# Projecting the prompt's queries already turned, and issuing six small transfers from ScalarE

## The chip, the cores and the metric

The kernel runs on one core of one Trainium2 chip, in float32. The time is the device time of one launch, in microseconds (us). Three runs of the kernel before gave 1217.21, 1217.6 and 1217.3 us, with a median of 1217.3.

## The reference

One step of a hybrid decoder layer, for a prompt of 256 tokens and for 8 sampled sequences of 4 tokens each, with a width of 1024:

```
h = rmsnorm(x) * g1 ; rq, rk, rv, rg, mq, mk, mv = split(h @ w_in)      # seven blocks of 512 columns
ret  = chunked retention of rq, rk, rv (4 heads of 128), gated by silu(rg)
moba = softmax attention of mq over mk, mv (8 heads of 64):
       prompt: causal over its own 256 tokens
       sampled: the best 3 of 8 past blocks of 256 cached tokens, and its own 4 tokens
y = x + concat(ret, moba) @ w_out
y = y + sum over the top 4 of 32 experts of gate * (clamped SwiGLU(rmsnorm(y) * g2 @ w_gate_up + b) @ w_down + b)
out = rmsnorm(y) * gf ; also mk, mv and the new retention states are outputs
```

Each sampled sequence reads 2048 cached keys and values through a page table. The 32 experts' weights are 403 MB of the 501 MB that are moved.

## The kernel before, in words

Each engine has its own program, written out by hand, and waits on semaphores; nothing is reordered. Weights come to TensorE (PE) in float32, so that each matmul of the program stands twice in the records.

**The queues.** SyncE (SP) issues nearly all plain transfers on one queue, in order (line 2246 to 2330): the constants, the input x, the first block of `w_in` in two halves (semaphores `block0_half` and `win_in[0]`), then a block each time one of three buffers `win` is free, then the retention state, the router and the experts' weights. GpSimd (POOL) issues the gathers from the caches on its own queue: 32 units of keys, `k_raw`, of 1 MB each into 4 buffers, then 16 sets of values, then the stores of the retention states (2221 to 2226). Unit 2 of the keys waits for `win_in[0]`; from unit 4 on each waits until VectorE (DVE) has turned the unit four before it. ScalarE (ACT) issues four small transfers of gains at the start, on a third queue.

**The start.** PE runs a matmul of 512 columns and six tiny ones (line 498), then turns the gains, waits for x, and turns x tile by tile. ACT and DVE copy the result to `h_t`, multiplied by the gain. The prompt's tiles are not yet divided by their root mean square there; that factor (`stat[:, 6:8]`) is applied when a projected block is evacuated.

**The projections.** `prompt_part(b, tile)` projects one block of 512 columns for 128 tokens into a bank of the ring A (banks 0 and 1, evacuated by ACT); `sample_part(b)` does it for the 32 sampled tokens. Block 0 is mq. Its sampled queries go to DVE (line 1692) and ACT, which spread them over `qk`; its prompt tiles are evacuated to z and later turned by `slot_transposes(0)`, 12 PE transposes whose result ACT copies to `mq_t`. DVE does not turn the third unit of keys before the sampled queries are copied.

**The keys.** `k_transposes` on DVE turns the 32 units one by one (line 1680); `k_unit` on PE scores them, two units at a time, at places within the projections that the table `K_AT` lists. After the last unit DVE chooses the blocks and ACT takes the exponentials.

**The rest.** The value sets, prompt attention, retention and the output projection follow. In the prompt's softmax a factor `SCALE` multiplies the maximum (1804) and the argument of the exponential (1408, 1413).

**The experts.** Parts of 2 MB, six for an expert, go through a ring of nine slots. SP issues part n+9 when PE has counted `w_used` for part n; parts 0 to 8 are issued by `load_turn` from 2306 to 2336, between the transfers of late constants, of `x_s` (the sampled tokens' x, for the residual), of the biases `b_gate_up` and of `b_down`. The loop takes the experts in 16 pairs.

## Time and profile before

| | |
|---|---|
| median of three runs | 1217.3 us |
| profiled execution | 1219.96 us, of which the span on the core is 1218.1 us |
| PE busy | 1183.7 us (97%) |
| DVE, ACT, POOL busy | 381.8, 240.6, 61.8 us |
| moved | 500.64 MB, mean 411 GB/s |
| chain that ended last | PE 74%, DMA 23% |

The profile shows one execution. A busy share says how much of the span an engine works, not whether it sets the end; a transfer queue that never runs empty can set the end while PE looks busy, and so the stages have to be read apart. 1.9 us of the execution lie around the span.

### The profile page before, as it was taken

To read this page: it belongs to the slowest core of one execution; us is meant where nothing else is said; L and a number is where in the kernel's file an instruction comes from. 1 tells how busy PE (TensorE), PEld (TensorE's weight loads), DVE (VectorE), ACT (ScalarE), POOL (GpSimd) and SP (SyncE) were. 2 spreads that over 40 slices of the span, in tenths; PEclk is the share of its full clock that TensorE was granted. 3 is DMA by queue.
4 is the path that set the end of the run, shared out by engine and by line. 5 is a ranking of instruction groups with operands and counts; after the bars stand their busy time and mean duration, and the time that the engine had idled before them with its cause. 6 is when DMAs were issued, how large, how long until landed. Compare 5 with 4: busy or idle time off the path is not lost.

```text
span 1218.1 us, 17291 instructions
## 1 busy us (share of the span) xinstructions
PE 1183.7 (97%) x7276; PEld 508.2 (42%) x7276; DVE 381.8 (31%) x536; ACT 240.6 (20%) x577; POOL 61.8 (5%) x67
## 2 busy tenths in 40 slices
PE   8999999999999999999999999999999999999996
PEld 5555545545343443434343434434343434343432
DVE  4999975534112122111111111211111111111113
ACT  4111262423011212112110102111111111111112
POOL 3222111310000000000000000000000000000000
PEclk9999999999999999999999999999999999999999
DMA  9999999999999999999999999999999999999996
GB/s 353 412 385 390 363 361 383 381 406 359 414 428 428 428 427 427 429 429 430 426 428 429 430 427 428 430 429 427 428 430 429 429 427 428 429 429 427 428 426 246
DMA packets 50510, 500.64 MB, mean 411 GB/s; under 512 B 5676, under 2 KB 6340, under 8 KB 19364
## 3 DMA queue, kind: packets, MB, share of 16 engines
q1 hardware_dynamic: 42756, 430.28, 84.4%
q0 software_dynamic: 7520, 69.47, 14.1%
q8 instruction: 32, 0.52, 0.2%
q10 hardware_dynamic: 192, 0.28, 0.1%
q14 instruction: 10, 0.08, 0.0%
HBM read 495.29 MB, written 4.72 MB: 410 GB/s over the span
## 4 chain that ended last, share of the span: by engine, by line
PE 74%; DMA 23%; DVE 1%; ACT 1%; issue 0%; SPq 0%; DVEq 0%
PE psum L1066 24%; DMA arena<-w_gate_up 18%; PE psum L1097 14%; PE psum L554 8%; PE psum L959 6%; DMA arena<-w_down 3%; PE psum L979 3%; PE psum L537 3%; PE psum L646 2%; PE psum L965 2%; PE psum L991 2%; PE psum L775 2%; PE psum L998 1%; DMA arena<-w_in 1%; DMA arena<-x_sample 1%; PE psum L473 1%
## 5 line engine op out<-in xcount | busy, mean ns | idle before, releaser
L1066 PE MATMUL psum<-arena 128*64 128x512 f32 x1920 | 421.8, 594 | 12.0 <-DMA arena<-w_gate_up 12.0
L1066 PEld LDWEIGHTS psum<-arena 128*64 128x64 f32 x1920 | 134.9, 137 | 295.3 <-issue 267.2
L2031 DVE TENSOR_SCALAR arena<-psum 128x512 f32<-128x512 f32 x32 | 22.1, 692 | 675.3 <-PE psum L1066 636.3
L1097 PE MATMUL psum<-arena 128*64 128x512 f32 x960 | 212.6, 595 | 0.0
L1246 ACT ACTIVATE arena<-psum 64x512 f32<-64x512 f32 (+6 forms) x193 | 97.9, 510 | 386.0 <-PE psum L1097 170.6
L1680 DVE STREAM_TRANSPOSE arena<-arena 128x2048 f32<-128x2048 f32 x32 | 121.5, 4042 | 1.7 <-DMA arena<-cache_k,arena 1.6
L1097 PEld LDWEIGHTS psum<-arena 128*64 128x64 f32 x960 | 66.2, 136 | 124.3 <-issue 122.5
L554 PE MATMUL psum<-arena 128*128 128x512 f32 x224 | 104.8, 612 | 1.0 <-ACT arena L1246 0.7
L1535 ACT ACTIVATE arena<-arena 128x512 f32<-128x512 f32 x30 | 18.9, 631 | 412.9 <-DVE arena L2031 412.9
L959 PE MATMUL psum<-arena 128*128 128x128 f32 x512 | 76.9, 293 | 0.2 <-DVE arena L1943 0.2
L959 PEld LDWEIGHTS psum<-arena 128*128 128x128 f32 x512 | 66.4, 199 | 16.7 <-issue 12.7
L1246 ACT ACTIVATE arena<-psum,arena 128x128 f32<-128x128 f32 (+2 forms) x162 | 49.2, 404 | 112.5 <-PE psum L554 57.0
L979 PE MATMUL psum<-arena 128*128 128x512 f32 x128 | 63.5, 618 | 0.0
L554 PEld LDWEIGHTS psum<-arena 128*128 128x128 f32 x224 | 40.8, 192 | 50.8 <-issue 48.7
L2054 DVE TENSOR_TENSOR arena<-psum,arena 128x512 f32<-128x512 f32 (+1 forms) x80 | 48.1, 633 | 12.9 <-PE psum L979 12.6
L2185 POOL DMA_INDIRECT arena<-cache_k,arena x32 | 32.4, 1013 | 93.6 <-DVE arena L1680 79.1
L537 PEld LDWEIGHTS psum<-arena 128*32 128x32 f32 x1024 | 27.9, 110 | 14.2 <-issue 7.4
L979 PEld LDWEIGHTS psum<-arena 128*128 128x128 f32 x128 | 21.6, 188 | 29.2 <-issue 23.6
L537 PE MATMUL psum<-arena 128*32 128x128 f32 x1024 | 33.6, 275 | 0.2
L991 PE MATMUL psum<-arena 32*64 32x512 f32 x248 | 33.7, 613 | 0.0
L965 PE MATMUL psum<-arena 32*128 32x128 f32 x256 | 32.4, 329 | 0.0
L646 PE MATMUL psum<-arena 128*32 128x512 f32 x256 | 31.2, 605 | 0.0
(262 smaller groups left out, 690.1 us busy)
## 6 DMA issues: line engine op xcount, KB each, us to landing
arena<-w_gate_up SPq DMA_DIRECT2D x128, 2048.0 KB, 31.5
arena<-w_down SPq DMA_DIRECT2D x60, 2048.0 KB, 32.4
arena<-w_in SPq DMA_DIRECT2D x6, 2048.0 KB, 23.4
arena<-w_down SPq DMA_DIRECT2D x7, 1024.0 KB, 35.7
arena<-w_out SPq DMA_DIRECT2D x2, 2048.0 KB
arena<-w_in SPq DMA_DIRECT2D x2, 1024.0 KB, 11.9
out<-arena POOLq DMA_DIRECT2D x1, 2048.0 KB, 24.4
out<-arena SPq DMA_DIRECT2D x3, 512.0 KB
```

Source lines behind the costliest of these rows:

```text
L537: last = mm(psum[NS * c:NS * (c + 1), bank, P * (n % 4):P * (n % 4 + 1)], qk[:, g, 4 * c + x, :], kt[:, 4 * c + x, :], start=x == 0, stop= ...
L554: last = mm(psum[:, bank, :], h_t[:, k, tile * P:(tile + 1) * P], w[:, k, :], start=k == 0, stop=k == KC - 1)
L646: last = mm(psum[NS * j:NS * (j + 1), bank, :], pt[:, r, s::4], v_raw(n)[:, r, :], start=half == 0 and r < 4, stop=half == 1 and r >= 4, s ...
L959: mm(o, hn[:, tile, cols], sel[:, tile].rearrange("p a b -> p (a b)"), start=tile == 0, stop=False, skip_group_check=True)
L965: last = mm(o, hn[rows, 2, cols], sel[rows, 2].rearrange("p a b -> p (a b)"), start=False, stop=True, skip_group_check=True)
L979: last = mm(psum[:, 3 + half, :], sgt[:, P * tile:P * (tile + 1)], out2[:, 512 * half:512 * (half + 1)], start=True, stop=True)
L991: mm(psum[64 * g:64 * (g + 1), b, :], esel[E * b:E * (b + 1), e, :], bgu[E * b:E * (b + 1), g, :], start=True, stop=False, skip_group_chec ...
L1066: last = mm(psum[64 * g:64 * (g + 1), b, :], xt[:, 2 * kk + m, lhs], gate_slot[slot][:, m, c:c + 512], start=False, stop=kk == 3 and m == ...
L1097: last = mm(psum[64 * g:64 * (g + 1), 2, :], at_sb[:, m, SLOTS * q:SLOTS * (q + 1)], down_slot[slot][:, m, 512 * g:512 * (g + 1)], start=q ...
L1246: return nc.scalar.activation(out, in_, ACT.Copy, scale=scale)
L1680: v.transpose(kt_sb(u).rearrange("p (e b r) -> p r e b", e=16, b=32), k_raw[:, u % 4, :]).then_inc(k_trans, 1)
L2054: v.tensor_tensor(dst, got, dst, ALU.add).then_inc(comb_added, 1)
```

## The change

Block 0 is projected for the prompt with the weights as the stationary operand, so that the result stands turned: for each of four groups of 128 columns (`turned_queries(c, half)`) eight matmuls of 256 columns, the first four of all groups on the first half of the weights. The four results use both banks of ring A and both of ring V. ACT copies them to `mq_t`; z is no longer written for these tiles, and the eight transposes of 128 columns go. The queries are now without the factor of the root mean square, which the softmax takes up (`stat[:, 20:24]`). The sampled queries go to bank 7 and stand between the first halves and the second. The six tiny matmuls and 28 no-operations (`place_loop`) of block 0 go. Units 2 and 3 of the keys wait for `block0_half`. The late constants, `x_s` and the biases are issued by ACT, at two places of its program; SP waits at the first of them for `sum1` instead of `o_norm1`, and else goes on with the weights.

```diff
@@ -404,6 +404,7 @@
+        q_full, q_copied = sem("q_full"), sem("q_copied")
@@ -453,9 +454,9 @@
         V_SETS = PAGES
-        K_AT = {(0, 1): (5,), (1, 0): (2, 7), (1, 1): (5,), (2, 0): (1, 5), (2, 1): (2, 7), (3, 0): (1, 7),
+        K_AT = {(1, 0): (2, 7), (1, 1): (5,), (2, 0): (1, 5), (2, 1): (2, 7), (3, 0): (1, 7),
                 (3, 1): (4,), (4, 0): (0, 6), (4, 1): (4,), (5, 0): (1, 6)}
-        assert 2 * sum(map(len, K_AT.values())) == K_UNITS
+        assert 2 * sum(map(len, K_AT.values())) == K_UNITS - 2
 
@@ -494,8 +495,6 @@
             stay_awake(5, 1)
-            for _ in range(6):
-                mm(psum[:, 5, 0:4], ident, ident[:, 0:4], start=True, stop=True)
             pe.wait_ge(gains_in, 64)
@@ -544,13 +543,11 @@
                 if tile == 0:
-                    pe.wait_ge(*((win_in[b % 3], 16 * (b // 3 + 1)) if b else (block0_half, 16)))
+                    pe.wait_ge(win_in[b % 3], 16 * (b // 3 + 1))
                 w = win[:, b % 3]
                 for k in range(KC):
-                    if b == 0 and tile == 0 and k == 4:
-                        pe.wait_ge(win_in[0], 16)
                     last = mm(psum[:, bank, :], h_t[:, k, tile * P:(tile + 1) * P],
@@ -565,26 +562,48 @@
 
-            def slot_transposes(slot):
+            def slot_transposes(slot, tiles):
 
                 return [transposes(A, [z[0:COLS[tile], slot, tile, c * P:(c + 1) * P] for c in range(4)],
-                                   COLS[tile]) for tile in range(TILES)]
-
-            prompt_part(0, 0)
-            q_bank = A.bank()
-            mark["q_sample"] = (a_full, sample_part(0), q_bank)
-            mq = prompt_part(0, 1)
-            mark["block0"] = (a_full, A.n)
+                                   COLS[tile]) for tile in tiles]
+
+            turned_banks = [ring.banks[(ring.n + i) % 2] for ring in (A, V) for i in range(2)]
+
+            def turned_queries(c, half):
+
+                for k in range(4 * half, 4 * half + 4):
+                    last = mm(psum[:, turned_banks[c], 0:LP], win[:, 0, k, c * P:(c + 1) * P], h_t[:, k, 0:LP],
+                              start=k == 0, stop=k == KC - 1)
+                if half == 1:
+                    (A if c < 2 else V).filled(last)
+
+            pe.wait_ge(block0_half, 16)
+            for c in range(4):
+                turned_queries(c, 0)
+            pe.wait_ge(win_in[0], 16)
+            for k in range(KC):
+                for j in range(4):
+                    last = mm(psum[NS * j:NS * (j + 1), 7, 0:P], h_t[:, k, LP:TOK],
+                              win[:, 0, k, j * P:(j + 1) * P], start=k == 0, stop=k == KC - 1)
+            last.then_inc(q_full, 1)
+            for c in range(4):
+                if c == 3:
+                    k_unit(0)
+                    k_unit(1)
+                    units_done[0] = 2
+                turned_queries(c, 1)
+            mark["block0"] = (d_full, V.n)
+            mark["turned_q"], mark["turned_banks"] = V.n, turned_banks
             prompt_part(1, 0)
             mark["z1"] = [(a_empty, mk)]
-            pe.wait_ge(a_empty, mq)
-            slot_transposes(0)
+            pe.wait_ge(q_copied, 1)
+            slot_transposes(0, (2,))
             prompt_part(2, 0)
             pe.wait_ge(a_empty, mk)
-            mkt = slot_transposes(1)
+            mkt = slot_transposes(1, range(TILES))
             prompt_part(2, 1)
@@ -1350,7 +1369,6 @@
 
-            evacuate_block(z[:, 0])
             act.wait_ge(qt_ready, 1)
@@ -1358,15 +1376,20 @@
             ins.then_inc(qk_ready, 1)
-            evacuate_sample(z[0:NS, 0, 2, :])
-            evacuate_block(z[:, 0], 1)
+            for j in range(4):
+                ins = copy(z[0:NS, 0, 2, P * j:P * (j + 1)], psum[NS * j:NS * (j + 1), 7, 0:P])
+            ins.then_inc(q_copied, 1)
+            for c in range(2):
+                A.wait_full(act)
+                A.emptied(copy(mq_t[:, c, 0:LP], psum[:, A.bank(), 0:LP]))
+            for c in range(2, 4):
+                act.wait_ge(d_full, mark["turned_q"] + c - 3)
+                copy(mq_t[:, c, 0:LP], psum[:, mark["turned_banks"][c], 0:LP]).then_inc(d_empty, 1)
             evacuate_scores(0)
             evacuate_sample(z[0:NS, 1, 2, :])
-            evacuate_t(mq_t, 0)
-            evacuate_t(mq_t, 1)
             evacuate_t(mq_t, 2)
@@ -1406,11 +1429,11 @@
                 ins = nc.scalar.activation(s_prompt[:, b, :], s_prompt[:, b, :], ACT.Exp,
-                                           bias=pm[:, 16 + b:17 + b], scale=SCALE,
+                                           bias=pm[:, 16 + b:17 + b], scale=stat[:, 20:21],
                                            accum_out=pm[:, 32 + b:33 + b])
                 s = s_prompt[:, 8 + 2 * h:10 + 2 * h, :]
-                ins = nc.scalar.activation(s, s, ACT.Exp, bias=pm[:, 24 + h:25 + h], scale=SCALE,
+                ins = nc.scalar.activation(s, s, ACT.Exp, bias=pm[:, 24 + h:25 + h], scale=stat[:, 21:22],
                                            accum_out=pm[:, 40 + h:41 + h])
@@ -1495,12 +1518,25 @@
 
+            act.wait_ge(*mark["o_norm1"])
+            a = table["iota"][0]
+            act.dma_start(at(LT, 448), t["shape_consts"][:, a:a + 448]).then_inc(late_in, 16)
+            a, n = table["ones"]
+            act.dma_start(ones, t["shape_consts"][:, a:a + n]).then_inc(late_in, 16)
+            act.wait_ge(y_zero, 1)
+            act.dma_start(y[0:NS, 2, :], x_s).then_inc(y_s_in, 16)
             root(0, 0)
             scaled(0, 0)
+            act.wait_ge(state_stored, 16)
+            for b in range(2):
+                act.dma_start(bgu[E * b:E * (b + 1)],
+                              t["b_gate_up"][0].rearrange("e (g b c) -> b e g c", g=2, b=2)[b]).then_inc(bias_in, 16)
+            act.wait_ge(moe_zero, 1)
+            act.dma_start(out2[0:E, :], t["b_down"][0]).then_inc(bias_in, 16)
             turned(2, 0, KC)
@@ -1687,9 +1723,11 @@
             k_transposes(1, 2)
-            q_full, q_n, q_bank = mark["q_sample"]
-            dve.wait_ge(q_full, q_n)
-            v.transpose(q_t32, psum[:, q_bank, 0:P]).then_inc(qt_ready, 1)
+            v.tensor_scalar(stat[:, 20:22], stat[:, 6:8], SCALE, None, ALU.mult)
+            v.tensor_scalar(stat[:, 22:24], stat[:, 6:8], -SCALE, None, ALU.mult)
+            V.n += 2
+            dve.wait_ge(q_full, 1)
+            v.transpose(q_t32, psum[:, 7, 0:P]).then_inc(qt_ready, 1)
             dve.wait_ge(qt_ready, 1)
@@ -1801,7 +1839,8 @@
             link(v.reduce_max(pm[:, 8:16], s_prompt[:, 8:24, :].rearrange("p (h b) t -> p h (b t)", h=8), axis=AXX))
-            v.tensor_scalar(pm[:, 16:32], pm[:, 0:16], -SCALE, None, ALU.mult).then_inc(p_bias, 1)
+            v.tensor_scalar(pm[:, 16:24], pm[:, 0:8], stat[:, 22:23], None, ALU.mult)
+            v.tensor_scalar(pm[:, 24:32], pm[:, 8:16], stat[:, 23:24], None, ALU.mult).then_inc(p_bias, 1)
             choose(1)
@@ -2179,7 +2218,7 @@
                 if u == 2:
-                    pool.wait_ge(win_in[0], 16)
+                    pool.wait_ge(block0_half, 16)
                 if u >= 4:
@@ -2308,25 +2347,14 @@
             load_turn(2)
-            sp.wait_ge(*mark["o_norm1"])
-            a = table["iota"][0]
-            sp.dma_start(at(LT, 448), t["shape_consts"][:, a:a + 448]).then_inc(late_in, 16)
-            a, n = table["ones"]
-            sp.dma_start(ones, t["shape_consts"][:, a:a + n]).then_inc(late_in, 16)
-            sp.wait_ge(y_zero, 1)
-            sp.dma_start(y[0:NS, 2, :], x_s).then_inc(y_s_in, 16)
+            sp.wait_ge(*mark["sum1"])
             sp.wait_ge(st2_ready, 1)
             sp.wait_ge(state_stored, 16)
-            for b in range(2):
-                sp.dma_start(bgu[E * b:E * (b + 1)],
-                             t["b_gate_up"][0].rearrange("e (g b c) -> b e g c", g=2, b=2)[b]).then_inc(bias_in, 16)
             load_turn(5)
-            sp.wait_ge(moe_zero, 1)
-            sp.dma_start(out2[0:E, :], t["b_down"][0]).then_inc(bias_in, 16)
             sp.wait_ge(wo_full, 3)
```

PE's program from its start (L487, L498: filling matmuls; L501 to L473: gains and x turned; L554: prompt parts; L520: sampled part; L537: units of keys). Before:

```order
L487 MATMUL psum<-arena 128x512
L498 MATMUL psum<-arena 128x4 x6
L501 MATMUL psum<-arena 128x20
L503 MATMUL psum<-arena 128x4 x2
L473 MATMUL psum<-arena 128x128 x16
L473 MATMUL psum<-arena 128x32 x8
L487 MATMUL psum<-arena 128x512 x2
L554 MATMUL psum<-arena 128x512 x8
L520 MATMUL psum<-arena 32x128 x32
L554 MATMUL psum<-arena 128x512 x6
L537 MATMUL psum<-arena 32x128 x32
```

After (L575: turned queries; L586: sampled part; L536: units of keys; L551: prompt parts of block 1):

```order
L488 MATMUL psum<-arena 128x512
L500 MATMUL psum<-arena 128x20
L502 MATMUL psum<-arena 128x4 x2
L474 MATMUL psum<-arena 128x128 x16
L474 MATMUL psum<-arena 128x32 x8
L488 MATMUL psum<-arena 128x512 x2
L575 MATMUL psum<-arena 128x256 x16
L586 MATMUL psum<-arena 32x128 x32
L575 MATMUL psum<-arena 128x256 x12
L536 MATMUL psum<-arena 32x128 x32
L575 MATMUL psum<-arena 128x256 x4
L551 MATMUL psum<-arena 128x512 x3
```

Sixteen matmuls of 256 columns stand ahead of the sampled part where eight of 512 stood; the tiny ones are gone. SP's queue among the first experts' weights, before:

```order
L2294 DMA arena<-w_gate_up 128x4096 x3
L2313 DMA arena<-shape_consts 128x448
L2315 DMA arena<-shape_consts 128x128
L2317 DMA arena<-x_sample 32x1024
L2294 DMA arena<-w_gate_up 128x4096
L2294 DMA arena<-w_down 128x4096
L2325 DMA arena<-b_gate_up 32x2x512 x2
L2294 DMA arena<-w_down 128x4096
L2329 DMA arena<-b_down 32x1024
L2294 DMA arena<-w_gate_up 128x4096 x3
```

And after:

```order
L2323 DMA arena<-state_ret 128x32x128
L2339 DMA arena<-router_w 128x8x32
L2340 DMA arena<-router_b 128x32
L2343 DMA arena<-x_prompt 128x2x1024
L2333 DMA arena<-w_gate_up 128x4096 x4
L2333 DMA arena<-w_down 128x4096 x2
L2333 DMA arena<-w_gate_up 128x4096 x3
```

The other six stand in ACT's program. The biases, three of them, stand between the work on tile 0 and on the sampled tile of the residual. ACT's program there before (128x4x128: the turned tile 0 copied; 128x1024 next: it scaled; 128x8x32: the turned sampled tile copied; L1481: its squares):

```order
L1246 ACTIVATE arena<-psum 128x4x128
L1246 ACTIVATE arena<-arena 128x1024
L1246 ACTIVATE arena<-psum 128x8x32
L1481 ACTIVATE arena<-arena 128x1024
L1483 ACTIVATE arena<-arena 128x1
```

And after:

```order
L1265 ACTIVATE arena<-psum 128x4x128
L1265 ACTIVATE arena<-arena 128x1024
L1536 DMA arena<-b_gate_up 32x2x512 x2
L1539 DMA arena<-b_down 32x1024
L1265 ACTIVATE arena<-psum 128x8x32
L1504 ACTIVATE arena<-arena 128x1024
```

Only weights are left on SP's queue there, and ACT waits for `state_stored` ahead of the biases.

## Rows read from the trace of the kernel before

**Rows 1.** The page: GB/s in 40 slices of the span.

```profile
GB/s 353 412 385 390 363 361 383 381 406 359 414 428 428 428 427 427 429 429 430 426 428 429 430 427 428 430 429 427 428 430 429 429 427 428 429 429 427 428 426 246
```

**Rows 2.** Chain that ended last, in the experts' loop: start, duration, what.

```profile
297.68 13.88 PE psum L1066 x64
353.69 13.88 PE psum L1066 x64
...
805.55 35.91 DMA arena<-w_gate_up
```

**Rows 3.** Windows: length, busy PE, PEld, DVE, ACT, POOL, then PEclk, DMA share, GB/s.

```profile
134.00:136.00 2.00, 2.00 (x54) 1.56 (x45) 2.00 (x2) 0.76 (x4) 0.00 (x0) 1.00 0.07 29
322.00:324.00 2.00, 2.00 (x12) 0.61 (x10) 0.00 (x0) 0.00 (x0) 0.00 (x0) 1.00 0.70 262
```

**Rows 4.** Timeline of the start: start, duration, engine, line, count [idle before <-releaser].

```profile
6.02 2.56 PE L498 MATMUL psum<-arena 128*128 128x4 f32 x12
15.03 3.60 PE L554 MATMUL psum<-arena 128*128 128x512 f32 x8
18.66 3.87 DVE L1680 STREAM_TRANSPOSE arena<-arena 128x2048 f32<-128x2048 f32 x1
18.90 3.70 PE L554 MATMUL psum<-arena 128*128 128x512 f32 x8 [0.27 <-DMA arena<-w_in]
19.64 1.00 POOL L2185 DMA_INDIRECT arena<-cache_k,arena  x1 [10.98 <-DMA arena<-w_in]
25.87 0.32 DVE L1692 STREAM_TRANSPOSE arena<-psum 128x128 f32<-128x128 f32 x1 [3.34 <-PE psum L520]
26.23 1.59 DVE L1697 COPY arena<-arena 32x32 f32<-32x32 f32 x8
29.38 34.08 DVE L1680 STREAM_TRANSPOSE arena<-arena 128x2048 f32<-128x2048 f32 x9 [1.56 <-DMA arena<-cache_k,arena]
```

**Rows 5.** Transfers issued from 3.0 to 3.5 us: KB each, us to landing.

```profile
arena<-w_in SPq DMA_DIRECT2D x1, 1024.0 KB, 8.4
```

**Rows 6.** Timeline, units of keys on PE and DVE, at 55 and from 139 us.

```profile
55.26 1.95 PE L520 MATMUL psum<-arena 128*32 128x128 f32 x64
...
139.15 3.95 DVE L1680 STREAM_TRANSPOSE arena<-arena 128x2048 f32<-128x2048 f32 x1
143.59 2.22 PE L537 MATMUL psum<-arena 128*32 128x128 f32 x64
```

**Rows 7.** Timeline and a window (columns as in rows 3) around the transposes of block 0.

```profile
59.35 1.06 PE L473 MATMUL psum<-arena 128*128 128x128 f32 x8 [1.55 <-ACT arena L1246]
60.79 3.52 PE L554 MATMUL psum<-arena 128*128 128x512 f32 x4 [0.38 <-ACT arena L1246]
61.00:62.00 1.00, 1.00 (x2) 0.48 (x3) 1.00 (x1) 0.77 (x4) 0.62 (x1) 0.50 1.01 420
```

**Rows 8.** Timeline, the first probabilities and their transposes.

```profile
154.14 0.67 ACT L1246 ACTIVATE arena<-psum,arena 128x512 f32<-128x512 f32 x1
155.54 0.71 PE L473 MATMUL psum<-arena 128*128 128x128 f32 x4
```

**Rows 9.** Timeline, 256 to 274 us.

```profile
256.42 0.50 SPq L2317 DMA_DIRECT2D arena<-x_sample  x1
264.38 1.06 ACT L1481 ACTIVATE arena<-arena 128x1024 f32<-128x1024 f32 x1 [7.24 <-DVE arena L1923]
268.95 1.14 ACT L1246 ACTIVATE arena<-arena 128x1024 f32<-128x1024 f32 x1
270.36 1.34 SPq L2325 DMA_DIRECT2D arena<-b_gate_up  x2
271.13 0.68 DVE L1929 TENSOR_TENSOR arena<-arena 32x512 f32<-32x512 f32 x1 [2.06 <-DMA arena<-x_sample]
272.47 0.68 PE L473 MATMUL psum<-arena 32*128 32x32 f32 x8 [0.76 <-DVE arena L1931]
273.19 0.39 ACT L1246 ACTIVATE arena<-psum 128x256 f32<-128x256 f32 x1 [3.10 <-PE psum L473]
```

## The prediction

> **What bounds the kernel now.** I read the page first, then the experts' part of the chain, then windows of the transfers, then the timeline of the first 60 us. On the page PE is busy for 97% of the span (the table), and from the twelfth slice to the last but one the core moves 426 to 430 GB/s without a dip [rows 1]. Both look like the bound. The chain separates them. PE takes 353.69 - 297.68 = 56.0 us for a pair of experts, while a pair has 12 x 2.10 = 25.2 MB, which at 428 GB/s need 58.8 us [rows 1, 2]. PE is the faster of the two, yet the first nine pairs run at its pace: nine parts are in the ring when it begins, and it gains 2.8 us on them with each pair. At 805 us it first waits 36 us at a stretch for weights [rows 2]. From then on the queue sets the time. The queue has had no gap since the one at 322 us (0.70 busy), and that gap, like one just before it, is there because all nine slots are full until PE frees one [rows 3]. So the end is fixed by the moment at which PE frees the first slots: if PE begins the loop earlier by S, and the first nine parts also come earlier by nearly S, the end comes earlier by S. The gap at 134 us (0.07 busy), where the keys are done and the first values wait for buffers, says that the transfers there follow the engines and can follow an earlier schedule [rows 3]. What counts is thus the time at which PE reaches 297.68.
>
> **The start.** The two tiles of block 0 cost PE the same either way: 16 matmuls of 512 columns or 32 of 256, all 128 rows deep, that is 4 x 3.6 us (eight records are 3.60 [rows 4]) both times. I count nothing for the shorter ones; if the weight loads showed through, a fifth more would be at most 3 us, of which 1.4 ahead of the sampled queries. What changes is the order. Now the sampled queries stand behind 16 short matmuls on the first half of the weights, 6.9 to 7.2 us, and need the second half, which is in use from 18.9 us on. The six tiny matmuls, 2.56 us [rows 4], stood ahead of the gains, and so of everything; their price is 0 if the gains land only when they end and 2.6 if they were long there. PE therefore starts block 0 at 12.4 to 15.0 and finishes the first halves at 19.5 to 22.2. The sampled part takes 1.95 where it stands later [rows 6], and 3.3 us where it stands now (from 18.90 + 3.70 to 25.87 [rows 4]), so DVE gets it between 21.4 and 25.5 instead of at 25.87, and after 0.32 + 1.59 us it is ready for unit 2 of the keys at 23.3 to 27.4 instead of 27.8 [rows 4].
>
> That unit is the second condition. It is issued at 19.64 and waited for until 29.38, 9.7 us later; DVE stood 1.56 us for it [rows 4]. Now it is issued when the first half of the weights is there, which is at 3.07 + 8.4 = 11.5 us [rows 5], 8.1 us earlier. It cannot use all of that, as units 0 and 1 are ahead of it on its queue (unit 1 is used at 18.66) and the second half and block 1 beside it. Its bounds are 11.5 + 9.7 = 21.2 and 18.66 + 9.7 = 28.4. I take 26.9, nearer to the later end, as the transfers are saturated and must bring units 3 to 5 sooner too. From unit 2 on DVE works without a gap (nine units in 34.08 us [rows 4]) until the last, which ends at 143.1 [rows 6]. So the chain of keys moves by D = 29.38 - 26.9 = 2.5 us, with 1.0 (28.4) and 6.1 (23.3) as bounds.
>
> **PE among the keys.** PE gains more than that by itself: about 2 us where the transposes of block 0 stood, since it waited 1.55 us between them for ACT; and 1.7 us behind them, where the granted clock is 0.50, the level of 1.2 GHz, and four records take 3.52 us instead of the 1.8 of rows 4 [rows 7]. But it cannot pass the keys. The last pair of units starts at 143.59 and its second unit 0.95 us later, when DVE has been done for 144.5 - 143.1 = 1.4 us [rows 6]. PE can move by D + 1.4 at most, and does, since its own gain is larger. What it gains beyond becomes waits at `k_unit`. Then ACT comes in: it has exponentials to take that follow DVE's last unit, and frees the bank of block 5 at 154.14 + 0.67, 0.7 us ahead of the transposes at 155.54 [rows 8]. When ACT moves by 2.5 and PE by 3.9, PE waits 0.7 here. PE leaves this stage S = 2.5 + 1.4 - 0.7 = 3.2 us earlier. Between there and 256 us I see no wait of PE that does not move with it.
>
> **The six transfers.** `x_s` is issued at 256.42 behind three parts of weights, and DVE stood 2.06 us until it landed, at 271.1; PE stood 0.76 for what DVE made of it [rows 9]. On ACT's queue nothing is ahead of it. I count the whole 0.8 us; the bounds are 0 and 0.8. The waits and issues at the first place cost nothing: ACT's next work is the squares at 264.38, before which it idles 7.24 us, and the three issues take about 1.4 us by SP's (0.50 for one [rows 9]). At the second place ACT issues three for about 1.8 us (1.34 for two [rows 9]) between 270.1, when the scaling begun at 268.95 ends, and 273.19, when it copies the sampled tile; the cover is 3.1 us. This cover is gone if the store of the states, for which ACT now waits, does not come earlier as PE does; it landed at 270.36 [rows 9]. Weights on SP's queue are issued up to 2.3 us sooner, which is worth nothing, as the queue is full there.
>
> The Trainium skill (DMA: Bandwidth & Descriptors, Queues, rings and completion order) says that SP and ACT each own a row of queues, and that each transfer engine takes packets from the rows in turn. By this `x_s` would land in a few us; the sum stays, as its bound is PE's 0.8. The same rule speaks against the earlier gather: packets of unit 2 would be taken in turn with those of the second half of the weights, and all the rest be late by what the gather gains.
>
> **The sum.** 2.5 + 1.4 - 0.7 + 0.8 = 4.0 us. The profiled execution has a span of 1218.1 and 1219.96 in all, and would come to 1216.0; it is 2.7 us (0.22%) above the median of 1217.3. Taken from the median, the forecast is 1213.3 us, 0.33% less. With the bounds of D and of the 0.8 the gain is 1.7 to 7.6.
>
> **Rivals.** (a) *The keys come hardly earlier.* The transfers are 1.0 busy from 5 us on, so a gather issued 8 us sooner may only trade places with blocks 1 and 2, and unit 3 or 4 becomes the one that DVE waits for. D falls to 1.0 or below and the gain to 1 to 2.4: 1215.7. For it: no gap in the transfers there. Against it: blocks 1 and 2 are wanted late.
> (b) *The clock.* PE now waits for keys where it did not, several us in all. The wait of 1.55 us was followed by a clock of 0.50, which cost 1.7 us [rows 7]. One such stretch late among the keys, with its slack of 1.4 used up, takes 1.7 off: 1215.0. The skill's page TensorE: Matmul & The Clock Gate (HAM oscillation) says as a rule that gaps between bursts throttle the array again and again. The trace agrees in that single wait; by the rule at every stage, two or three stretches would take the whole gain.
> (c) *Both chains move wholly*: gains early, D near 6, gain above 6: 1210.5.
> (d) *Slower: ACT held at the state store.* ACT stands in order, and PE needs its copy of the sampled tile 1.5 us after it is turned. If PE moves by 4 and the store not at all, most of the gain goes. If the store lands later than now, because weights are issued 2.3 us sooner beside it, each further us is lost. At 277 instead of 270.4 PE is 3 us later than now: 1220.3. It decides from a landing at about 274 on.
> (e) *No effect*: PE reaches the loop earlier but the nine parts do not, since the first slices already run at 353 to 412 GB/s and the transfers bring no more [rows 1]. The gap at 134 us speaks against it [rows 3]; it gives 1217 to 1216.
>
> **Chances.** The forecast (gain 2.4 to 6) 0.66; (c) 0.06; (a) and (b) at gains under 2.4 together 0.14; (e) 0.07; (d) 0.07. A difference of 0.2% is about what a measurement here can tell from none: it is 2.4 us. Faster by more: 0.66 + 0.06 = 0.72. Within: 0.14 + 0.07 = 0.21. Slower: 0.07. The range is 1210.6 to 1216.9: its lower end is a gain of 6.7 between the forecast's bounds and its upper end takes in (a), (b) and half of (e).
>
> **What would show it.** DVE's first long row of turned keys begins at 26.9 (now 29.38), and its last unit ends at about 140.6. PE's 1.55 us wait after block 1 is gone and so is the window with clock 0.50; instead PE waits for L1680's successor. The first expert matmul starts at 293.7. `x_s` has no waiter. ACT's wait for the state store is short. The gap at 134 us shrinks by about 2.5 us. I am wrong if the keys start earlier and the loop does not, or if the loop starts earlier and the nine parts are late (no gap after 300 us).

## The result and the profile after

The kernel after takes 1225.87 us (median of six runs, 1224.59 to 1228.27) where the kernel before took 1217.26 (six runs, 1216.35 to 1218.72): ratio 1.0067, with a 95% interval of 1.0057 to 1.0078. It is slower by 8.6 us, and the forecast was 1213.3, with 1216.9 as the upper end of its range. The profiled execution took 1226.76 us, its span is 1225.0.

| | before | after |
|---|---|---|
| profiled execution, span | 1219.96, 1218.1 us | 1226.76, 1225.0 us |
| block 0 begins on PE | 15.03 | 12.21 |
| PE begins on its second half | 18.90 | 23.78 |
| unit 2 of the keys begins on DVE | 29.38 | 29.47 |
| residual and output projection begin (`L775`, after `L794`) | 256.49 | 255.54 |
| turning of the sampled tile | 272.47 | 277.73 |
| loop of the experts begins | 297.6 | 304.6 |
| from there to the end of the span | 920.5 | 920.4 |

The last two rows say where the time is: all of it is lost before the loop, between 268 and 283 us, and PE reached 255 us less than 1 us ahead. Of the page, one row shows it:

```profile
GB/s 358 408 381 399 374 359 372 380 413 310 353 431 427 427 427 429 429 429 429 429 429 428 428 428 428 429 428 429 429 429 428 430 428 428 428 429 430 428 423 251
```

The tenth slice (276 to 306 us) is at 310 where it was at 359, and the eleventh at 353 where it was at 414; from the twelfth on both kernels are at about 428 [rows 1]. Here is PE's timeline (start, duration, engine, line, operation, count, idle before and its releaser), with windows of the profile (busy time of PE, PEld, DVE, ACT, POOL, granted clock, share of the transfers, GB/s) and two rows of DVE, at the start of the kernel after:

```profile
12.21 7.07 PE L575 MATMUL psum<-arena 128*128 128x256 f32 x32
23.78 3.64 PE L586 MATMUL psum<-arena 128*32 128x128 f32 x64 [4.50 <-DMA arena<-w_in]
24.00:26.00 2.00, 2.00 (x44) 1.86 (x40) 0.00 (x0) 0.00 (x0) 0.18 (x1) 0.50 1.01 410
27.49 0.32 DVE L1730 STREAM_TRANSPOSE arena<-psum 128x128 f32<-128x128 f32 x1 [5.08 <-PE psum L586]
29.47 7.75 DVE L1716 STREAM_TRANSPOSE arena<-arena 128x2048 f32<-128x2048 f32 x2
```

Block 0 does start early, at 12.21. Then PE stands 4.50 us for the second half of its weights, which in the kernel before was in use from 18.90 [rows 4]. After that wait the granted clock is 0.50, the level of 1.2 GHz, and the sampled queries take 3.64 us where they take 1.95 at the full clock. DVE gets them at 27.49, not at 25.87 [rows 4], and unit 2 starts where it started before, with its gather there (no wait stands in the last row). Of the forecast's 3.2 us ahead of the six transfers, 0.95 are left at 255 us; with D at zero the forecast's own steps give 1.4 - 0.7 = 0.7.

The second place, ACT, DVE and PE between 256 and 282 us of the kernel after, with a window and, last, issues of transfers (KB each, median us from issue to landing):

```profile
256.06 0.48 ACTq L1527 DMA_DIRECT2D arena<-x_sample  x1
276.39 0.68 DVE L1968 TENSOR_TENSOR arena<-arena 32x512 f32<-32x512 f32 x1 [8.27 <-DMA arena<-x_sample]
276.60 1.34 ACTq L1536 DMA_DIRECT2D arena<-b_gate_up  x2
277.73 1.06 PE L474 MATMUL psum<-arena 32*128 32x32 f32 x8 [6.97 <-DVE arena L1970]
278.72 3.35 PE L794 MATMUL psum<-arena 128*128 128x512 f32 x4
279.58 0.39 ACT L1265 ACTIVATE arena<-psum 128x256 f32<-128x256 f32 x1 [10.44 <-PE psum L474]
276.00:278.00 2.00, 0.27 (x3) 0.27 (x3) 1.61 (x3) 0.00 (x0) 0.00 (x0) 0.50 0.86 320
...
out<-arena POOLq DMA_DIRECT2D x1, 2048.0 KB, 31.5
arena<-x_sample ACTq DMA_DIRECT2D x1, 128.0 KB, 20.3
```

`x_s` comes 20.3 us after its issue (14.7 before), DVE stands 8.27 us for it [2.06 in rows 9] and PE 6.97 [0.76 in rows 9]. The states' store takes 31.5 us instead of 24.4, so ACT, which now waits for it, issues the biases at 276.60 and not at 270.36. And PE goes on at a clock of 0.50: 1.06 for 0.68 us and 3.35 for 1.98 (rows 9 and, for the same records of `L775` in the kernel before, 273.08 to 275.06 us). The account of the loop's start: -0.95 at 255 us, +6.21 of wait, +0.38 +1.37 of clock, together 7.0, which is 304.6 - 297.6.

### The profile page after: what moved, and what is told of

The parts are those of the page before. It is cut to its first block, busy times and chain, and to the rows that moved or that the text cites. A ratio compares the mean times of both kernels' runs of the same rounds, so it can differ in the third digit from the quotient of the medians.

```text
span 1225.0 us, 17318 instructions
## 1 busy us (share of the span) xinstructions
PE 1180.2 (96%) x7288; PEld 510.6 (42%) x7288; DVE 381.8 (31%) x539; ACT 240.7 (20%) x577; POOL 62.5 (5%) x67
## 4 chain that ended last, share of the span: by engine, by line
PE 66%; DMA 24%; DVE 5%; issue 3%; ACT 1%; SPq 0%; ACTq 0%; DVEq 0%
PE psum L1085 24%; DMA arena<-w_gate_up 18%; PE psum L1116 14%; PE psum L978 6%; DVE arena L1716 3%; DMA arena<-w_down 3%; PE psum L998 3%; PE psum L551 3%; PE psum L665 2%; PE psum L984 2%; PE psum L1010 2%; DMA arena<-x_sample 2%; DMA arena<-w_in 2%; PE psum L794 2%; PE psum L1017 1%
## 5 line engine op out<-in xcount | busy, mean ns | idle before, releaser
L1265 ACT ACTIVATE arena<-psum 128x512 f32<-128x512 f32 (+6 forms) x195 | 98.2, 506 | 398.8 <-PE psum L1116 170.6
L1571 ACT ACTIVATE arena<-arena 128x512 f32<-128x512 f32 x30 | 18.9, 631 | 412.9 <-DVE arena L2070 412.9
L551 PE MATMUL psum<-arena 128*128 128x512 f32 x192 | 88.6, 604 | 1.5 <-ACT arena L1265 1.3
L978 PEld LDWEIGHTS psum<-arena 128*128 128x128 f32 x512 | 66.4, 199 | 16.7 <-issue 12.7
L998 PE MATMUL psum<-arena 128*128 128x512 f32 x128 | 63.5, 618 | 0.0
L551 PEld LDWEIGHTS psum<-arena 128*128 128x128 f32 x192 | 34.6, 189 | 42.7 <-issue 42.1
L474 PE MATMUL psum<-arena 128*128 128x128 f32 (+1 forms) x172 | 24.7, 291 | 10.4 <-DVE arena L1970 7.0
L998 PEld LDWEIGHTS psum<-arena 128*128 128x128 f32 x128 | 21.6, 188 | 29.2 <-issue 23.6
L536 PE MATMUL psum<-arena 128*32 128x128 f32 x1024 | 32.5, 275 | 1.1 <-DVE arena L1716 1.0
L536 PEld LDWEIGHTS psum<-arena 128*32 128x32 f32 x1024 | 26.8, 110 | 14.2 <-issue 10.9
## 6 DMA issues: line engine op xcount, KB each, us to landing
arena<-w_gate_up SPq DMA_DIRECT2D x128, 2048.0 KB, 31.5
out<-arena POOLq DMA_DIRECT2D x1, 2048.0 KB, 31.5
```

Of the source, the lines that this page charges most:

```text
L536: last = mm(psum[NS * c:NS * (c + 1), bank, P * (n % 4):P * (n % 4 + 1)], qk[:, g, 4 * c + x, :], kt[:, 4 * c + x, :], start=x == 0, stop= ...
L551: last = mm(psum[:, bank, :], h_t[:, k, tile * P:(tile + 1) * P], w[:, k, :], start=k == 0, stop=k == KC - 1)
L978: mm(o, hn[:, tile, cols], sel[:, tile].rearrange("p a b -> p (a b)"), start=tile == 0, stop=False, skip_group_check=True)
L998: last = mm(psum[:, 3 + half, :], sgt[:, P * tile:P * (tile + 1)], out2[:, 512 * half:512 * (half + 1)], start=True, stop=True)
L1265: return nc.scalar.activation(out, in_, ACT.Copy, scale=scale)
```

## The mechanism: queues are served packet by packet

The profile gives, for a stretch, the packets, the bytes and the share of the transfer engines' time of each queue. q1 is SP's, q0 is POOL's, q10 is ACT's. From 16 to 20 us, the kernel before:

```profile
q1 hardware_dynamic: 607, 1.21, 81.3%
q0 software_dynamic: 58, 0.34, 20.9%
```

and the kernel after:

```profile
q0 software_dynamic: 178, 1.33, 79.9%
q1 hardware_dynamic: 177, 0.34, 22.2%
```

In the kernel after the counts are equal to one packet, and the bytes are not: a packet of a gather has 7.5 KB (1.33 MB / 178), one of `w_in` 1.9 KB. While a gather runs, it takes 80% of the bytes. In the kernel before this stretch belonged to the weights, since unit 2 was issued at 19.64 only [rows 4]; in the kernel after units 2 and 3 were issued at 12.47 and 13.78, into the middle of it.

From 264 to 266 us and, last, from 266 to 270 us, before:

```profile
q0 software_dynamic: 123, 0.50, 65.2%
q1 hardware_dynamic: 118, 0.26, 34.3%
...
q1 hardware_dynamic: 266, 1.13, 79.8%
q0 software_dynamic: 109, 0.38, 25.7%
```

and after, from 266 to 270 us:

```profile
q1 hardware_dynamic: 81, 1.28, 75.7%
q0 software_dynamic: 81, 0.33, 21.2%
q10 hardware_dynamic: 81, 0.04, 3.5%
```

Again equal counts, 81 each: one packet of 0.5 KB on ACT's queue for one of 16 KB of the experts' weights, about 20 a us on each queue. (From 266 us on the counts of the kernel before differ, because its store runs out: 93 packets of it pass from 266 to 268 us and 16 from 268 to 270.) Over the whole execution ACT's queue has 736 packets for 192 before, and 240 in a kernel that puts `x_s` alone there (experiment 2): `x_s` is 48 packets, 32 rows and 16 more. By the same count a late constant of 128 rows is 144. So the last packet of `x_s` is the 336th, and 336 / 20 = 16.8 us; in the kernel after ACT's queue moves none before 258 us and exactly 336 from there to 276. Before, the same small packets stood on SP's own queue and took turns with nothing but the store, about 60 a us on each queue from 264 to 266: in the 8 us from 262 on the store moved 288 packets, after only 172. So the store is late because 16 KB packets of weights moved into the place that the short ones had left on SP's queue. Whether the third queue also holds it by itself isn't shown: no run takes the short packets off SP's queue without putting them on ACT's. The Trainium skill says (DMA: Bandwidth & Descriptors, Queues, rings and completion order) that each transfer engine goes round the queue rows that have work, packet by packet. The trace agrees: 178 and 177, then 81, 81 and 81. The prediction quoted this and did not count packets.

## Experiments

**1. Each half of the change alone.** `turned_only` is the kernel after with the six transfers back on SP as before; `late_only` is the kernel before with the six on ACT:

```diff
+            act.wait_ge(*mark["o_norm1"])
...
+            act.dma_start(ones, t["shape_consts"][:, a:a + n]).then_inc(late_in, 16)
+            act.wait_ge(y_zero, 1)
+            act.dma_start(y[0:NS, 2, :], x_s).then_inc(y_s_in, 16)
...
+            act.wait_ge(state_stored, 16)
...
-            sp.wait_ge(*mark["o_norm1"])
+            sp.wait_ge(*mark["sum1"])
```

> The changed kernel with the six small transfers back on SyncE, at their old places; the turned queries and the earlier gathers stay. Theory (packets in turn): the loss of 8.6 us is made by the late transfers, since in the changed kernel PE is still 0.9 us ahead of the kernel before at 255 us and 7.0 behind at the experts' loop. So 1216 to 1217, loop start near 296.7, x_sample landing near 14.7 us after its issue. Rival (the start did it: the second half of the first block landed 4.9 us later and half clock followed): near 1222 to 1226. The wait for the second half of block 0 (4.5 us) stays under both.

> The kernel before with the six small transfers alone moved to ScalarE, at the two places of the change. Theory: x_sample lands 20 us after its issue instead of 14.7, the state store after 31 instead of 24.4, PE waits about 7 us for the sum of the sampled tile and then runs at half clock; 1224 to 1226. Rival (the start did it): 1217, or up to 0.8 less.

`turned_only`: 1215.59 us (ten runs, 1214.06 to 1219.05) beside 1217.14, ratio 0.999 (0.998 to 1.0). `late_only`: 1226.69 us (four runs, 1224.01 to 1227.0), ratio 1.0074 (1.0057 to 1.0091), `x_s` after 20.4 us, the store after 31.6, the loop at 305.2. The six transfers are the whole loss, 9.5 us, and the turned queries take back about 1. `turned_only` did better than expected: its loop starts at 294.9 (expected 296.7), and PE's wait for the second half, which was to stay at 4.5 us, was 1.55 in its profile (experiment 6).

**2. `x_s` alone on ACT.** `turned_xs_act` is `turned_only` with one of the six on ACT's queue:

```diff
+            act.wait_ge(y_zero, 1)
+            act.dma_start(y[0:NS, 2, :], x_s).then_inc(y_s_in, 16)
...
-            sp.wait_ge(y_zero, 1)
-            sp.dma_start(y[0:NS, 2, :], x_s).then_inc(y_s_in, 16)
```

> As turned_only, but x_sample alone is issued by ScalarE, the other five small transfers stay on SyncE. Theory (packets in turn): 32 packets of 4 KB with nothing ahead of them on their queue; 20 packets a us pass on each queue beside weights, so it lands within 3 to 6 us, DVE does not wait, 0.8 us less than turned_only. Rival (ScalarE's queue is slow beside weights whatever is on it): it lands after some 20 us, PE waits 7 us, 7 us more than turned_only.

1215.1 us (ten runs, 1212.92 to 1217.13), ratio 0.9985 (0.9975 to 0.9994). `x_s` lands 6.6 us after its issue (expected 3 to 6), nobody waits for it, and the store takes 24.1 us. With 48 packets it took 6.6 us and with 336 20.3: 288 packets in 13.7 us are 21 a us, the rate of the counts above. So the prediction's sentence on ACT's queue is right for this kernel and was wrong for the one it spoke of. Its term of 0.8 us is there too: PE is 2.99 us ahead of the kernel before at 255 us and 3.80 at the loop. The loop starts at 293.8, where the forecast had 293.7; experiment 6 says how much of that is luck.

**3. The order on the queue.** `late_xs_first` is `late_only` with `x_s` ahead of the two constants.

```diff
+            act.wait_ge(y_zero, 1)
+            act.dma_start(y[0:NS, 2, :], x_s).then_inc(y_s_in, 16)
             a = table["iota"][0]
...
-            act.wait_ge(y_zero, 1)
-            act.dma_start(y[0:NS, 2, :], x_s).then_inc(y_s_in, 16)
```

> The kernel before with the six late transfers on ACT's queue, but `x_s` issued ahead of the two late constants. By theory A (packets in turn, so what counts is what stands ahead on the same queue) `x_s` lands 5 to 8 us after its issue and DVE waits for nothing. The states' store has the same queues beside it as with the six alone, so it lands about 31 us after its issue, and ACT, which waits for it before it issues the biases and copies the sampled tile, holds PE for 4 to 5 us: loop start at 301 to 303, 1221 to 1223 us, ratio 1.004. Rival: `x_s` was the whole loss; then 1216.5 us and a loop start near 297, with the store in front of no one. Rival: the order on the queue decides nothing; then 1226 as before.

1224.77 us (four runs), ratio 1.0053 (1.0038 to 1.0068); loop at 303.25. Both lie a little above what was expected. DVE, ACT's queue and PE of this kernel, and its landings:

```profile
268.68 0.67 DVE L1942 TENSOR_TENSOR arena<-arena 32x512 f32<-32x512 f32 x1
276.68 1.34 ACTq L1513 DMA_DIRECT2D arena<-b_gate_up  x2
279.23 1.29 PE L867 MATMUL psum<-arena 128*32 128x160 f32 x16 [5.30 <-ACT arena L1246]
...
out<-arena POOLq DMA_DIRECT2D x1, 2048.0 KB, 31.0
arena<-x_sample ACTq DMA_DIRECT2D x1, 128.0 KB, 7.0
```

DVE has `x_s` without a wait. The store is as late as ever, ACT issues the biases and `b_down` from 276.68 to 278.65 before it copies the sampled tile, and PE stands 5.30 us for that copy, followed by 1.4 us of slower clock (1.29 for 0.75, 2.84 for 1.98; granted 0.50 from 280 to 282 us). The two waits of the kernel after ran beside each other; when one goes, the other is left: from the start of the residual at 255 us to the loop it is 47.1 us here, 49.7 in `late_only` and 41.1 in the kernel before, so only 2.6 of 8.5 us come back.

**4. The same bytes in more packets.** `late_quarters` is `late_only` with `x_s` in four transfers.

```diff
-            act.dma_start(y[0:NS, 2, :], x_s).then_inc(y_s_in, 16)
+            for j in range(4):
+                act.dma_start(y[0:NS, 2, 256 * j:256 * (j + 1)], x_s[:, 256 * j:256 * (j + 1)]).then_inc(y_s_in, 16)
```

> The kernel before with all six late transfers on ACT's queue, and `x_s` brought as four transfers of 256 columns instead of one of 1024: the same bytes in four times as many packets (4 x 32 rows of 512 or 1024 bytes for 32 rows of 4096, and four times the closing packets, 192 for 48). Theory A, a queue beside the weights is served by count of packets, at about 20 packets a us: 144 packets more are 7.2 us more, `x_s` lands about 27.6 us after the issue of its first piece (20.4 without the split), DVE waits for it some 15 us instead of 8.4, and the loop of the experts starts about 7 us later than with the six alone, at 312. Rival B, it is served by bytes: the landing stays at 20 to 21 us and the loop at 305. Rival C, the transfer is slow because ACT is held at its issue: then the issue of the first piece moves and the landing after it does not.

One run, 1230.46 us. DVE has `x_s` at 279.37, 22.9 us after the issue of its first piece at 256.45, and the loop starts at 308.1: 2.9 us later than with one transfer, 2.5 counted from 255 us. That is neither 20.4 (by bytes) nor 27.6 (by packets at 20 a us, with the loop at 312); and ACT issued all four pieces from 256.45 to 258.4, so it was not held. The packets from 272 to 276 us, and from 276 to 278:

```profile
q1 hardware_dynamic: 92, 1.43, 84.2%
q0 software_dynamic: 61, 0.19, 12.3%
q10 hardware_dynamic: 89, 0.06, 4.7%
...
q1 hardware_dynamic: 31, 0.31, 62.2%
q10 hardware_dynamic: 104, 0.06, 10.8%
q0 software_dynamic: 2, 0.00, 0.1%
```

Up to 276 ACT's queue moves 22 packets a us, one for one with the weights. Then the store is complete, the weights that were issued run out, and the last 104 packets go in 2 us. The rate belongs to a queue that has neighbours, and the expectation had carried it past their end: at 20 a us those 104 packets would have taken 5.2 us. That is 3.2 of the 4.7 us between 27.6 and 22.9; the other 1.5 stay open.

**5. First three or last three.** `late_first3` has the constants and `x_s` on ACT and leaves the biases on SP; `late_last3` the other way round. Both start from the kernel before; the lines of the second:

```diff
+            act.wait_ge(state_stored, 16)
+            for b in range(2):
+                act.dma_start(bgu[E * b:E * (b + 1)],
...
+            act.wait_ge(moe_zero, 1)
+            act.dma_start(out2[0:E, :], t["b_down"][0]).then_inc(bias_in, 16)
```

> The kernel before with the first three late transfers alone (the two constants and `x_s`) on ACT's queue; the biases stay on SP behind the states' store. Theory: two separate costs come from a third queue beside weights and store. `x_s` is behind 288 packets of its own queue and lands 20 us after its issue, which holds PE until 277.8 as with all six; and the store lands 31 us after its issue, but ACT no longer waits for it, only SP does. So this is as slow as all six: loop start at 304.5 to 305.5, 1225 to 1227 us. Rival: the waits that ACT carries for the biases are the loss; then the loop starts at 299 or earlier.

> The kernel before with the last three late transfers alone (the biases) on ACT's queue, so that ACT waits for the states' store, and the first three on SP as before. Theory: with nothing on ACT's queue while the store runs, it lands 24 to 25 us after its issue, at about 270.5; ACT issues the three from 270.4 to 272.3 and copies the sampled tile at 273.2 as before: nobody is late, loop start 297 to 298, 1216 to 1218.5 us, ratio 0.999 to 1.001. Rival: ACT's wait for the store is itself the loss (the store lands late whenever SP issues weights sooner, or three issues take longer than the cover of 3.1 us); then ACT's copy comes at 276 or later and the loop at 301 to 303.

`late_first3`: 1227.31 us (four runs), ratio 1.0079 (1.0062 to 1.0096), loop at 305.4. `late_last3`: 1217.63 (ten runs), ratio 0.9995 (0.9986 to 1.0005), loop at 296.5. The store and `x_s` in the first, then in the second:

```profile
out<-arena POOLq DMA_DIRECT2D x1, 2048.0 KB, 31.7
arena<-x_sample ACTq DMA_DIRECT2D x1, 128.0 KB, 19.8
...
out<-arena POOLq DMA_DIRECT2D x1, 2048.0 KB, 22.8
arena<-x_sample SPq DMA_DIRECT2D x1, 128.0 KB, 13.3
```

So it is the move of the two constants: ahead of `x_s` they delay it on their own queue, and gone from SP's they delay the store on another; with `x_s` alone on ACT's queue (experiment 2) neither is late. A wait of ACT for the store costs nothing as long as they aren't there, as the store then lands before the cover ends. The forecast's cover of 3.1 us for the biases was right in itself.

**6. The start: which gathers run beside the second half.** `turned_gate3` is `turned_only`, and `xs_gate3` is `turned_xs_act`, with unit 3 held until all of block 0 has landed; `xs_gate2` is `turned_xs_act` with units 2 and 3 held. The edit of `xs_gate2`, then that of the other two:

```diff
-                    pool.wait_ge(block0_half, 16)
+                    pool.wait_ge(win_in[0], 16)
...
+                if u == 3:
+                    pool.wait_ge(win_in[0], 16)
```

> As turned_only, but of units 2 and 3 of the keys only unit 2 is let go at the first half of block 0, unit 3 waits for the second half as before. Theory (each queue gives one packet in turn, 8 KB for a gather, 2 KB for block 0): the second half lands after unit 2, near 21.4 us instead of 23.7, PE waits 2 instead of 4.5 us, DVE begins unit 2 near 26.6 instead of 29.5, the chain of keys ends 3 us earlier: 1213.5 to 1214.5. Rival (transfers share bytes, the gathers cost nothing and the landing at 23.7 has another cause): the second half still lands near 23.7 and the time is that of turned_only.

> The version with turned queries and `x_s` alone on ACT, but with the gathers of units 2 and 3 held until the second half of block 0 has landed. Theory: the early gather was what made the second half late; now it lands near 19, PE does not wait for it, and block 1 comes at about 34.8 as before. Unit 2 is then issued at about 19.6 and used about 28 to 29.4, as in the kernel before, so the chain of keys moves by 0 to 1 us and the time is that of the version without the gate within 1.5 us: 1215 to 1216.5. Rival: the second half is late for another reason (the turned products read it earlier, the transfer was never at 18.9), then PE still waits for it about 2 us and the landing stays near 21.5.

> The version with turned queries and `x_s` alone on ACT, with only unit 3 held until block 0 has landed, so that one gather and not two runs beside its second half. Theory: less of the second half is displaced, PE waits under 1 us for it, unit 2 is used at about 27.3, and the loop starts at 293.5 to 294; 1214.5 to 1215.5 us, ratio 0.998 to 0.999. If the best of the two changes added up in full, 1213.5. Rival: the gain of turned queries comes from the saved transposes alone and gates change nothing: 1215.1.

| | PE waits for the second half | unit 2 begins | loop begins | time | ratio |
|---|---|---|---|---|---|
| `turned_only` | 1.6 us | 25.41 | 294.9 | 1215.59 | 0.999 (0.998 to 1.0) |
| `turned_xs_act` | 1.88 | 26.09 | 293.8 | 1215.1 | 0.9985 (0.9975 to 0.9994) |
| `turned_gate3` | none | 27.32 | 293.7 | 1215.75 | 0.9997 (0.9985 to 1.001) |
| `xs_gate3` | 1.69 | 28.61 | 296.7 | 1216.88 | 0.9982 (0.9971 to 0.9993) |
| `xs_gate2` | none | 29.19 | 294.0 | 1217.0 | 1.0 (0.999 to 1.001) |

The ungated start, rows of PE and DVE in `turned_xs_act`, then POOL and DVE in `xs_gate2`:

```profile
21.76 1.95 PE L586 MATMUL psum<-arena 128*32 128x128 f32 x64 [1.88 <-DMA arena<-w_in]
26.09 7.71 DVE L1705 STREAM_TRANSPOSE arena<-arena 128x2048 f32<-128x2048 f32 x2
...
19.84 1.00 POOL L2213 DMA_INDIRECT arena<-cache_k,arena  x1 [10.45 <-DMA arena<-w_in]
29.19 4.01 DVE L1705 STREAM_TRANSPOSE arena<-arena 128x2048 f32<-128x2048 f32 x1 [1.44 <-DMA arena<-cache_k,arena]
```

With both gathers held, the second half is there at 19.8 and PE never waits for it, and DVE waits 1.44 us for unit 2 as in the kernel before. With neither held, PE waits and the keys are 3.1 us earlier (26.09 for 29.19). PE itself gains nothing by the gate: without the wait its sampled part takes 3.6 us in three pieces (20.11 to 23.75) instead of 1.95, as it took 3.3 in the kernel before, and the next matmuls start at the same time. In `turned_xs_act` and in `xs_gate2`:

```profile
23.64 5.45 PE L575 MATMUL psum<-arena 128*128 128x256 f32 x24
...
23.68 5.45 PE L575 MATMUL psum<-arena 128*128 128x256 f32 x24
```

What holds the pieces apart the profile doesn't show. That is the trade which the prediction's quotation spoke of, and it comes out near even: the five times lie within 2 us. `turned_gate3` missed its expectation (1213.5 to 1214.5 us, unit 2 near 26.6): its wait is gone, but unit 2 begins at 27.32. In its profile the first half came late too, with 0.42 us of wait for PE, and the gather with it, at 14.39. `xs_gate3` missed its expectation in the profile: its loop starts at 296.7 for 293.5 to 294, the granted clock is 0.50 from 158 to 160 us, and eight transposes there take 1.87 us instead of 1.17; besides, DVE gets the sampled queries at 26.64, 2.7 us after PE is done with them, and for what it waited there isn't shown.

`xs_gate2` has a ratio 0.0015 above that of `turned_xs_act`, though its loop starts at the same place. Its profile is of a lucky execution, the fastest of the ten. The same sixteen matmuls behind the same wait, in the kernel before and in `xs_gate2`:

```profile
207.33 3.39 PE L473 MATMUL psum<-arena 32*128 32x32 f32 x16 [1.56 <-DVE arena L1652]
...
205.86 1.96 PE L474 MATMUL psum<-arena 32*128 32x32 f32 x16 [1.56 <-DVE arena L1677]
```

In twelve of the fourteen profiles the granted clock falls to between 0.50 and 0.54 there, and PE takes 99.1 to 100.8 us from 157 to 255 us; in `xs_gate2` and `late_only` it stays at 1.00, and PE takes 97.8 and 97.6. What decides it isn't shown. So 1.3 us of the early loop of `xs_gate2` are this; and one of its ten executions, of 1222.81 us, makes 0.0005 of its ratio.

The prediction's start was met in this form, but not term by term: `turned_xs_act` has D = 29.38 - 26.09 = 3.3 us (forecast 2.5) and its loop starts 297.6 - 293.8 = 3.8 us earlier (forecast 4.0). By the forecast's own sum a D of 3.3 gives 3.3 + 1.4 - 0.7 + 0.8 = 4.8; but PE is only 3.15 us ahead at 157 us, so the 0.7 that it was to gain beyond D isn't there. In `turned_only` it is 2.63 ahead there with a D of 4.0, and in `xs_gate2` 1.47 with a D of 0.2. The near hit of 3.8 on 4.0 is in part luck.

The kernel after runs the same code up to 250 us and had D = 0 in its profile. Four profiles with this start put PE's use of the second half at 21.14, 21.76, 21.96 and 23.78 and unit 2 at 25.41, 26.09, 26.06 and 29.47. What makes it late in one execution wasn't found; the packets of each queue from 12 to 20 us are the same in all four to within 2%. Up to 12 us they are not: SP's queue had moved 1372 packets in the kernel after, 1398 in `turned_xs_act`, 1501 in `turned_only` and 1511 in `xs_tiny_moved`. At the 44 a us of the 8 us that follow, the 129 between the first and the third are 2.9 us, about the 2.6 between their starts; but `turned_xs_act` was only 26 ahead of the kernel after and 2.0 us earlier, so this is not all of it.

**7. The six tiny matmuls.** `xs_tiny` is `turned_xs_act` with them put back ahead of the gains; `xs_tiny_moved` has the same six behind the first halves of block 0. The edit of the first:

```diff
             stay_awake(5, 1)
+            for _ in range(6):
+                mm(psum[:, 5, 0:4], ident, ident[:, 0:4], start=True, stop=True)
             pe.wait_ge(gains_in, 64)
```

> The version with turned queries and `x_s` alone on ACT, with the six tiny matmuls put back ahead of the gains. Theory: the start of block 0 moves back by 1 to 2.6 us (12.8 to about 14 to 15.4), but PE waited 1.9 us for the second half of block 0 and that wait shrinks by as much; the sampled queries start at 21.8 to 22.4 and the keys' unit 2 is used at 26.1 to 26.8: 1215 to 1216.5 us, within 0.7 of the version without. Rival: the start sets it; then everything from 21.8 on is later by the full 2.6 us and so is the loop.

> The version with turned queries and `x_s` alone on ACT, with the same six tiny matmuls put not ahead of the gains but behind the first halves of block 0, where PE waited 1.9 us for the second half. With the six ahead of the gains, two things were late: the loop started 2.0 us later (295.78 for 293.81), and the loop took 926.7 us instead of 920.0, with 69 instead of 33 packets on the queue of instructions and PE without instructions for 2.25 us at a turn of the loop. Theory P, the second is a matter of where the loop stands in PE's program, which is now as long as with the six at the start: again 65 to 70 packets on that queue, 926 to 927 us from the loop's start to the end; the loop itself starts at 293.8 to 294.6, as the six cost nothing or up to 0.7 beside the wait; 1221 to 1222.5 us. Theory Q, it comes from the late start or from the place of the six: 33 packets, 920 us, 1214.5 to 1216 us.

`xs_tiny` took 1222.97 us (six runs), ratio 1.0044 (1.0029 to 1.0058), and `xs_tiny_moved` 1222.07 (six runs), ratio 1.0039 (1.0026 to 1.0052). Both are some 7 us slower than `turned_xs_act`, and the first had been expected within 0.7 us. The loop starts at 295.8 in `xs_tiny` and at 293.4 in `xs_tiny_moved`, and DVE gets the sampled queries at 27.50 and at 23.98, so that unit 2 begins at 29.48 and at 26.06. That isn't the price of the six alone. In `xs_tiny` block 0 begins at 17.90, 5.1 us later than in `turned_xs_act`: 0.9 because the first constant landed later (4.96 for 4.10), 2.4 for the six, and 1.8 because PE's filling matmuls took twice their time. In `xs_tiny` and in `turned_xs_act`:

```profile
14.33 3.78 PE L488 MATMUL psum<-arena 128*128 128x512 f32 x4
...
10.98 1.98 PE L488 MATMUL psum<-arena 128*128 128x512 f32 x4
```

The first halves lose 0.6 more (7.65 for 7.07), and the wait of 1.88 is gone, as had been expected. PE didn't wait ahead of these records and the windows there show a granted clock of 1.00; why they are slow stays open. The rest of the loss is behind the loop's start: 926.7 and 926.9 us to the end, where every other profile of this study has 919.1 to 920.5. PE where the loop turns for the first time, in `xs_tiny_moved` and in `turned_xs_act`, and the queue of instructions over the whole execution in the one and in the other:

```profile
462.35 1.09 PE L1012 MATMUL psum<-arena 32*64 32x512 f32 x8 [1.88 <-issue]
...
460.81 1.09 PE L1010 MATMUL psum<-arena 32*64 32x512 f32 x8
...
q8 instruction: 69, 1.13, 0.4%
...
q8 instruction: 33, 0.54, 0.2%
```

In `turned_xs_act` no packet of instructions moves from 460 to 985 us: the body of the loop is fetched once. In `xs_tiny` each turn brings 8 to 11 packets of 16 KB, and in both kernels PE stands four times ahead of `L1012`, 8.8 and 8.2 us in sum, for nothing that the profile shows (`issue`), right behind packets of instructions: in `xs_tiny_moved` one passes from 456 to 458 us and one from 458 to 460. Theory P is borne out: where the six stand doesn't matter, that PE's program ahead of the loop is longer by them does. The Trainium skill says (Runtime: NRT & Kernel Launch, Instruction fetch mechanics) that PE keeps 2048 instructions and is refilled in blocks of 16 KiB, and that a taken branch whose target isn't in the current window of two pages has to fetch it. The packets are of that size here; but where this loop is fetched anew it takes 8 to 11 of them a turn, and in `turned_xs_act` it turns for 525 us without one, so more than two are kept. The kernel before has 28 no-operations (`place_loop`) in block 0 beside its six, and 32 packets of instructions in all; so it isn't the length alone, but where the loop comes to stand. The change took out both. That the no-operations are there for this, as their name says, wasn't tried.

## Why the prediction was wrong

- **The six transfers: this step failed.** "On ACT's queue nothing is ahead of it" overlooked the two constants that the same change puts there, and their 288 packets. And that earlier weights on SP's queue are "worth nothing, as the queue is full there" overlooked that their packets take turns with those of the store. The term of +0.8 measured -6.2 of wait and -1.8 of clock in the kernel after. The late transfers alone cost 9.5 us in the medians (experiment 1).
- **Rival (d) had the right place** and a chance of 0.07. It asked for a store that lands late "because weights are issued 2.3 us sooner beside it"; it lands 7 us late because the constants' short packets left SP's queue to the weights (the counts above, experiment 5). Its time of 1220.3 took a landing at 277 and PE 3 us late; 276.6 was measured, but `x_s` was late as well and the clock fell. Where only the store is late (experiment 3) PE stands 5.30 us, as ACT first issues the three transfers, for 2.0 us, and loses 1.4 of clock.
- **The start: the second half was held fixed** at "in use from 18.9 us on". It moved to 21.1 to 23.8, as the two early gathers take turns with it. This step failed too, but in three of four profiles PE's wait was under 2 us, and D measured 3.3 to 4.0 for a term of 2.5. In the profile of the kernel after it measured 0.
- **Rival (b), the clock,** came twice in the kernel after where the kernel before has no such fall, behind the 4.50 us of wait at 19 us and the 6.97 at 270, and took 1.7 us each time. It is no sure thing: in `xs_gate3` it fell at 158 us behind waits of 0.68 and 0.23, and in the kernel after it stayed at 1.00 there behind 0.94 and 0.24; at 206 us it falls in twelve profiles of fourteen behind the same wait of 1.56. The window behind block 1 (0.50 at 61 us, [rows 7]) is gone, as forecast.
- **A reading of the chain** was wrong without harm. "At 805 us it first waits 36 us at a stretch": the 35.91 us of rows 2 are a transfer from its issue to its landing. PE's first wait for weights there is 0.45 us, at 836 us, the next 1.24, and all of them in the loop's first group of matmuls (`L1066`) come to 12.0 us. That the queue sets the end from there on stands.
- **What held:** the early start (12.21, a little ahead of 12.4 to 15.0), the price of the tiny matmuls (PE turns the gains at 6.18 for 8.51, so 2.3 of at most 2.6), the short matmuls at no extra cost (the first halves take 7.07 us), that PE cannot pass the keys and waits at `k_unit` instead (1.00 us at 105 us), and above all that the end moves with the loop's start: 919.1 to 920.5 us from there in twelve profiles with loops between 293.7 and 308.1, all but the two with the longer program.
- **The size of the gain.** Where only the start is changed, the medians give 1.6 us (`turned_only`) and 2.0 (`turned_xs_act`), the profiled loops start 2.7 and 3.8 us earlier. The one profile of the kernel before is of an execution 2.7 us above its median, and the sum was made against it. A part of the forecast's 4.0 was thus the luck of that execution; how much can't be said from one trace.

No version of this study is faster by more than 0.2%. The best are `turned_xs_act` (1215.1 beside 1217.14) and `xs_gate3` (ratio 0.9982), which agree within their intervals.

## What to carry to other kernels

Count packets, not bytes, when a transfer is moved to another queue: beside busy queues it gets one packet for each of theirs, so its time goes by its count and by the size of its neighbours' packets, not by its own bytes. On the queue that it leaves, long packets move up, and the other queues get fewer turns (here 172 packets of the store in 8 us for 288). Put what is waited for ahead of what isn't, and leave tables of short rows on the queue whose own long packets they can replace. Where a wait is taken away, look at the one that runs beside it, and where instructions are added or taken out ahead of a long loop, look at the queue of instructions.
